# Weight slabs, gate columns and the low-rank gate stored in the order in which they are loaded

## What was changed

The host stores each slab as 128 rows of 8 by 512 floats, so that one SBUF partition reads one row of 16 KB, where the kernel before reads 8 pieces of 2 KB for it. The gate columns of both layers become one tensor, one row of 1536 B for each partition, read by one DMA; before, four DMAs read pieces of 32 and 64 B. The low-rank gate is one DMA in place of two. The order of the loads and all that is computed stay the same.

```diff
@@ build @@
-    w_in_d = din("w_in", [DEPTH, D, D_IN])
+    w_d = din("w_slabs", [DEPTH, NSLAB, 128, KC, 512])
+    w8_d = din("w8_t", [128, DEPTH, KC, 24])
...
-    w2_d = din("gla_gate_w2", [DEPTH, 16, 256])
+    w2_d = din("gla_gate_w2_t", [16, DEPTH, 256])
...
-    w_out_d = din("w_out", [DEPTH, D, D])
@@ pool_prog @@
             def load_w(l, s):
-                if s < WO0_:
-                    src = w_in_d[l].rearrange("(k p) c -> p k c", p=128)[:, :, SLAB_COLS[s]:SLAB_COLS[s] + 512]
-                else:
-                    src = w_out_d[l].rearrange("(k p) c -> p k c", p=128)[:, :, (s - WO0_) * 512:(s - WO0_ + 1) * 512]
-                e.dma_start(out=w_slab(l, s), in_=src).then_inc(w_in[(NSLAB * l + s) % NSLOT], 16)
+                e.dma_start(out=w_slab(l, s), in_=w_d[l, s]).then_inc(w_in[(NSLAB * l + s) % NSLOT], 16)
...
-                e.wait_ge(S["w8_in"], 32 * DEPTH)
+                e.wait_ge(S["w8_in"], 16)
...
-            for l in layers:
-                wl = w_in_d[l].rearrange("(k p) c -> p k c", p=128)
-                e.dma_start(out=w8[:, l, :, 0:8], in_=wl[:, :, 2048:2056]).then_inc(S["w8_in"], 16)
-                e.dma_start(out=w8[:, l, :, 8:24], in_=wl[:, :, 3592:3608]).then_inc(S["w8_in"], 16)
-                e.dma_start(out=w2[:, l, :], in_=w2_d[l]).then_inc(S["w2_in"], 16)
+            e.dma_start(out=w8[:], in_=w8_d).then_inc(S["w8_in"], 16)
+            e.dma_start(out=w2[:], in_=w2_d).then_inc(S["w2_in"], 16)
             load_w(0, GQK_)
@@ pe_prog @@
                     if it == -2:
-                        e.wait_ge(S["w8_in"], 32 * DEPTH)
+                        e.wait_ge(S["w8_in"], 16)
...
                     if it == -2:
-                        e.wait_ge(S["w2_in"], 16 * DEPTH)
+                        e.wait_ge(S["w2_in"], 16)
@@ _prep_inputs (on the host) @@
+    w_in = np.asarray(inputs["w_in"], dtype=np.float32).reshape(DEPTH, KC, 128, D_IN).transpose(0, 2, 1, 3)
+    w_out = np.asarray(inputs["w_out"], dtype=np.float32).reshape(DEPTH, KC, 128, D).transpose(0, 2, 1, 3)
+    slabs = [w_in[..., c:c + 512] for c in SLAB_COLS] + [w_out[..., 0:512], w_out[..., 512:1024]]
+    w8 = np.concatenate([w_in[..., 2048:2056], w_in[..., 3592:3608]], axis=-1)
...
+        "w_slabs": f(np.stack(slabs, axis=1)),
+        "w8_t": f(w8.transpose(1, 0, 2, 3)),
...
+        "gla_gate_w2_t": f(np.asarray(inputs["gla_gate_w2"]).transpose(1, 0, 2)),
```

More of the change, by code:

```diff
@@ L1227, in _prep_inputs @@
     f = lambda a: np.ascontiguousarray(np.asarray(a, dtype=np.float32))
+    w_in = np.asarray(inputs["w_in"], dtype=np.float32).reshape(DEPTH, KC, 128, D_IN).transpose(0, 2, 1, 3)
+    w_out = np.asarray(inputs["w_out"], dtype=np.float32).reshape(DEPTH, KC, 128, D).transpose(0, 2, 1, 3)
+    slabs = [w_in[..., c:c + 512] for c in SLAB_COLS] + [w_out[..., 0:512], w_out[..., 512:1024]]
+    w8 = np.concatenate([w_in[..., 2048:2056], w_in[..., 3592:3608]], axis=-1)
     return {
         "x": f(inputs["x"][b]),
-        "w_in": f(inputs["w_in"]),
+        "w_slabs": f(np.stack(slabs, axis=1)),
+        "w8_t": f(w8.transpose(1, 0, 2, 3)),
         "conv_wt": f(np.asarray(inputs["conv_w"]).reshape(DEPTH, 4, 12, 128).transpose(3, 0, 2, 1)),
@@ L1233, in _prep_inputs @@
         "dn_dt_bias": f(inputs["dn_dt_bias"]),
-        "gla_gate_w2": f(inputs["gla_gate_w2"]),
+        "gla_gate_w2_t": f(np.asarray(inputs["gla_gate_w2"]).transpose(1, 0, 2)),
         "gate_b_t": f(np.asarray(inputs["gla_gate_b"]).reshape(DEPTH, 2, 128).transpose(2, 0, 1)),
         "norm_g_t": f(np.stack([np.asarray(inputs["dn_norm_g"]).T, np.asarray(inputs["gla_norm_g"]).T], axis=1)),
-        "w_out": f(inputs["w_out"]),
         "ln_g": f(inputs["ln_g"]),
```

## The computation

```python
def hybrid_layer(x, w_in, conv_w, dn_a_log, dn_dt_bias, gla_gate_w2, ..., w_out, ln_g, ln_b):
    proj = jnp.einsum("btd,de->bte", x, w_in)          # w_in: (1024, 3608) per layer
    (dn_q, dn_k, dn_v, dn_z, dn_b, dn_a,               # 512, 512, 512, 512, 4, 4 columns
     g_q, g_k, g_v, g_z, g_r) = _split(proj, IN_SIZES) # 256, 256, 512, 512, 16 columns
    dn_qkv = jax.nn.silu(causal_short_conv(concat([dn_q, dn_k, dn_v]), conv_w))
    ...                                                # delta rule, chunks of 64
    gate_logits = jnp.einsum("btr,re->bte", g_r, gla_gate_w2) + gla_gate_b
    ...                                                # gated linear attention, chunks of 16
    y = jnp.einsum("bte,ed->btd", concat([o_dn, o_gla]), w_out)
    return layer_norm(DEEPNORM_ALPHA * x + y, ln_g, ln_b)
```

## The kernel as it stood

| | before |
|---|---|
| time, median of 3 runs | 1255.39 us (1251.92 to 1293.09) |
| profiled execution, its own time | 1259.05 us |
| span of its slowest core (core 3) | 1257.5 us |
| spans of all 8 cores | 1248.8 to 1257.5 us |
| busy: PE / PEld / DVE / ACT / POOL | 88% / 64% / 54% / 53% / 45% |
| DMA packets, bytes | 38292, 66.32 MB; 25264 under 2 KB, of these 6800 under 512 B |
| GpSimd's queue (q0) | 27552 packets, 27.38 MB, 17.0% of the time of 16 DMA engines |

### One profiled run, no edit

One profiled execution on the slowest core, in us unless ns is written; L12 is line 12 of the kernel. 1 busy time (PEld: TensorE's weight loads), 2 busy tenths in 40 slices (PEclk: granted clock), 3 DMA queues, 4 the chain that ended last, 5 costly groups with the idle time before them and its releaser, 6 DMA issues.

```text
span 1257.5 us, 50392 instructions; the slowest of 8 cores (1248.8 to 1257.5 us)
## 1 busy us (share of the span) xinstructions
PE 1106.8 (88%) x19824; PEld 810.8 (64%) x19824; DVE 673.3 (54%) x1546; ACT 669.0 (53%) x1909; POOL 559.6 (45%) x875
## 2 busy tenths in 40 slices
PE   3578998989899998999998898999989899998773
PEld 3457766767676776666666676676767677676541
DVE  0134555565565646664554564655565565556554
ACT  1336556555555565555564556555555655655442
POOL 9433444445444453454454453453545344444222
PEclk9789999999999999999999999999999999999886
DMA  9995011111011111166164211111111011111110
GB/s 121 159 165 76 11 44 45 44 37 45 11 45 44 45 45 36 45 92 97 44 98 83 51 55 28 45 44 44 37 44 32 15 36 36 36 36 36 36 36 34
DMA packets 38292, 66.32 MB, mean 53 GB/s; under 512 B 6800, under 2 KB 25264, under 8 KB 38064
## 3 DMA queue, kind: packets, MB, share of 16 engines
q0 software_dynamic: 27552, 27.38, 17.0%
q1 hardware_dynamic: 10512, 35.72, 8.3%
HBM read 73.69 MB, written 16.78 MB: 72 GB/s over the span
## 4 chain that ended last, share of the span: by engine, by line
PE 65%; ACT 13%; issue 10%; DVE 8%; DMA 2%; POOL 2%; ACTq 0%; DVEq 0%; POOLq 0%
PE A L518 43%; PE I L518 13%; DMA w<-w_in 2%; ACT L866 2%; PE P L518 2%; DVE V L1025 2%; PE RO L518 2%; ACT og L866 2%; ACT ET L866 1%; ACT gA L866 1%; PE A L843 1%; PE RA L518 1%; PE TB L802 1%; DVE gB L1135 1%; DVE S L1028 1%
## 5 line engine op out<-in xcount | busy, mean ns | idle before, releaser
L518 PE MATMUL A<-xT,w 128*128 128x256 bf16 (+1 forms) x2176 | 277.2, 276 | 28.0 <-DMA w<-w_in 15.4
L518 PEld LDWEIGHTS A<-xT,w 128*128 128x128 bf16 (+1 forms) x2176 | 200.1, 98 | 66.3 <-issue 38.5
L518 PE MATMUL A<-w,xT 128*128 128x512 bf16 (+1 forms) x1024 | 196.4, 330 | 8.0 <-issue 3.3
L288 POOL TENSOR_TENSOR dgw<-ident,convw 128x1024 fp32r<-128x1024 f32 x96 | 182.0, 1896 | 0.0
L518 PEld LDWEIGHTS A<-w,xT 128*128 128x128 bf16 x1024 | 80.5, 98 | 82.8 <-issue 13.0
L518 PE MATMUL A<-raw,dgw 128*128 128x256 f32 x768 | 116.5, 295 | 12.5 <-issue 6.7
L518 PE MATMUL A<-w,oT 128*128 128x512 bf16 x512 | 123.6, 385 | 3.6 <-ACT oT L866 2.6
L518 PE MATMUL I<-V 32*32 32x32 f32 (+1 forms) x7168 | 102.6, 203 | 27.2 <-DVE V L1025 19.8
L518 PEld LDWEIGHTS I<-V 32*32 32x32 f32 x7168 | 87.6, 109 | 47.3 <-issue 39.2
L518 PEld LDWEIGHTS A<-raw,dgw 128*128 128x128 f32 x768 | 99.2, 192 | 19.3 <-issue 17.7
L1028 DVE SCALAR_TENSOR_TENSOR xr<-xr,A 128x512 f32<-128x512 f32 x64 | 44.0, 687 | 104.3 <-PE A L518 104.3
(11 more groups left out here) (179 smaller groups left out, 2353.3 us busy)
## 6 DMA issues: line engine op xcount, KB each, us to landing
xr<-x SPq DMA_DIRECT2D x32, 512.0 KB, 3.8
w<-w_in POOLq DMA_DIRECT2D x14, 1024.0 KB, 25.1
xa<-x POOLq DMA_DIRECT2D x32, 256.0 KB, 3.9
x<-xr SPq DMA_DIRECT2D x16, 512.0 KB, 2.9
y<-xr SPq DMA_DIRECT2D x16, 512.0 KB, 2.6
w<-w_out POOLq DMA_DIRECT2D x4, 1024.0 KB, 37.3
lng<-ln_g SPq DMA_DIRECT2D x2, 512.0 KB, 7.8
lnb<-ln_b SPq DMA_DIRECT2D x2, 512.0 KB, 9.7
```

Source lines behind the costliest of these rows:

```text
L288: return e.tensor_tensor(out=out, in0=in0, in1=in1, op=op)
L518: return e.matmul(out, lhsT=lhsT, rhs=rhs, start=start, stop=stop)
```

## Forecast, written ahead of the run

TensorE, 88% busy, was taken to set the pace over most of the span, weight transfers only in the lead-in; 8 + 1.5 + 2 + 1 = 12.5 us, from 1255.4 to 1243 us, range 1231 to 1255.

## Timing with the edit

Run time stayed within half a per cent, down by 0.45%.

The kernel after takes 1248.10 us (median; 1246.93 and up), the kernel before 1254.56 us over the same number of executions. The ratio is 0.9955, with a 95% interval of 0.9941 to 0.9968: 5.6 us less (4.0 to 7.4), where 12.5 us were forecast.

A forecast was written before the change was run, and what follows sets the result against it.

The forecast's parts named there:

- The wait of 8.08 us: Lead-in, before the 16-column gate matmul: gate columns land soon after slab V, before 34.8 us, so nearly all 8.08 us goes.
- The small pieces: Lead-in: four gate transfers, 4096 of 5296 packets under 512 B, cut the rate to 93 and 98 GB/s over some 6.5 us.
- Slab K: Lead-in, where slab K ends 7.33 us of TensorE idling at 19.62: expected 1 to 2 us sooner, 1.5 in the sum.
- The clock: After the gate-column wait: granted clock 0.56 for 12.54 us; a shorter wait gives back perhaps 2 us.
- the stall on "issue": Lead-in, amid the transfers: TensorE stood on "issue" for 4.12 us, of which 1 us was counted as gain.
- The lead: From lead-in to end: later slabs come earlier too and TensorE's queue only shifts, so the lead should be kept.
- 16 KB rows holding instruction fetches up: Rival: x rows and instruction fetches queue behind slabs; six stalls like 4.12 us cost 25, about 1268 us; no separate chance.

## Afterwards

### Why the prediction was right in direction and twice too large

The direction and the place were right: the gain is made in the lead-in, where the loads set the pace, and the main cause of the 5.6 us is that the gate columns land 6 to 7 us sooner (the matmul on them, below the gate matmul, started at 40.1 and 41.5 us in two executions of the kernel before and at 34.2 us after, mean of 8 cores). Most of what reached the end belongs to the gate transfers: changed alone they gave 3.5 us (2.0 to 5.0), the slab rows alone 1.0 us (-0.4 to 2.5). Iteration 0 is the first whole iteration behind the lead-in; its start measures the lead that was won. The forecast of 12.5 us failed in its sizes and in one rival that it set aside.

**The wait of 8.08 us was to go almost whole.** This was the largest term and it was mis-sized twice. First, 8.08 us was one core of one execution; the mean of its cores was 6.45, that of another execution of the same kernel 4.53. The page shows the slowest core, and the mean span of that execution was 1251.9 us where 24 others averaged 1247.2. Second, 2.81 us of the wait remained, for the gate columns still stood behind slab V in the queue. With the two gate transfers moved ahead of slab V, the wait was gone, iteration 0 started 3.0 us earlier, and the time was 1244.0 us, 4 us less again. So the wait itself gave back 1.7 to 3.6 us, not 8. The gate columns landed about where the prediction put them, before 34.8 us (the gate matmul started at 34.2 us on the mean, 35.3 on the slowest core); but TensorE was there at 31.4 on the mean, 3.7 to 4.2 us sooner than before. The sum added slab K's gain to the whole wait, though an earlier arrival makes the wait longer when the landing does not move with it: 9.5 us were summed up to this matmul, and 5.9 to 7.3 came.

**The small pieces were to be the cause.** They were under half of the lead, and most of the time. In the records the 4096 gate pieces took 27 to 29 ns each on the mean, 7.1 us of all 16 DMA engines. On core 3 they passed from 31.6 to 42.2 us before and the 128 rows, with the gate transfers changed alone, from 30.4 to 35.6; GpSimd had issued them all by 13 us, so the landing hung on the transfers and not on their issue. The gate transfers changed alone brought iteration 0 forward by 2.7 to 4.0 us of 7.1 to 8.5 (against two executions of the kernel before) and the time down by 3.5 us of 5.6. The Trainium skill, in "DMA: Bandwidth & Descriptors", section Specifications, gives 512 B as the least size for line rate; the trace agrees in direction, 117 GB/s while the pieces passed and 156 without them.

**Slab K was to come 1 to 2 us sooner from larger rows.** That was right for slab K (0.7 to 1.5 us), though not from the rows it was read from: the stretches at 187 to 253 GB/s also carried 2.1 MB on SyncE's queue, in rows of 4 KB that were written as float32, without a conversion. The 16 KB rows raised the rate while slabs K, Q and V passed from about 152 to about 168 GB/s. With the slab rows changed alone, iteration 0 started 3.5 to 4.8 us earlier, more than the 1.5 that the sum held for them.

GpSimd's issuing took less time too, which no term held. The timeline of GpSimd before, the fourth slab's issue and the first convolution weights:

```profile
13.19 1.00 POOL L307 DMA_DIRECT2D w<-w_in  x1
...
24.36 1.96 POOL L288 TENSOR_TENSOR dgw<-ident,convw 128x1024 fp32r<-128x1024 f32 x1
```

and after:

```profile
8.54 0.57 POOL L303 DMA_DIRECT2D w<-w_slabs  x1
...
21.07 1.90 POOL L288 TENSOR_TENSOR dgw<-ident,convw 128x1024 fp32r<-128x1024 f32 x1
```

An issue takes 0.57 us in place of 1.00, and there are four fewer, so the convolution weights are ready 3.3 us sooner, and a wait of TensorE on GpSimd before the first convolution is gone, which before was this row:

```profile
26.79 1.18 PE L518 MATMUL A<-raw,dgw 128*128 128x256 f32 x8 [1.95 <-POOL raw L388]
```

With the gate transfers changed alone these weights were begun as early (20.83 us), but TensorE was then at the gate matmul at 33.2 us on the mean, for it now waited for slab Q. With the slab rows changed alone it was there at 31.9, and with both at 31.4. So the larger part of its earlier arrival needed the faster slabs.

**The clock was to give 2 us, the stall on "issue" 1 us.** Behind the start of the gate matmul the granted clock rose from 0.56 to 0.74, but the way from there to iteration 0 shortened only from 21.2 to 20.0 us, since it runs through other engines. One wait in it, on GpSimd's scaling of the gate columns, is 3.2 us in both kernels, first before and then after:

```profile
49.45 0.36 PE L518 MATMUL A<-w,xT 128*128 128x8 bf16 x8 [3.21 <-POOL w L336]
```
```profile
41.88 0.35 PE L511 MATMUL A<-w,xT 128*128 128x8 bf16 x8 [3.22 <-POOL w L332]
```

The stalls on "issue" gave nothing back: over iteration 0 TensorE stood on it for 5.1 and 4.7 us in two executions before and for 5.6 after (mean of 8 cores). Together the lead at iteration 0 was 7.1 to 8.5 us where 12.5 were summed.

**The lead was to be kept to the end.** A lead won by order is: with the gate transfers ahead of slab V the end moved by as much as iteration 0 did, or more. But the 16 KB rows take some back where slabs pass under running work. Iteration 0 took 38.4 to 39.0 us on the mean of the cores in the three kernels with 16 KB rows throughout, and 37.3 to 38.2 in four executions in which the slabs that pass there had small pieces; the three iterations around the change of layers (14 to 16), where the second layer's slabs pass, took 115.1 to 116.6 against 114.3 to 115.5. That is 1.1 us and 0.9 us between the group means, and in the second stretch the groups overlap. With the slab rows alone changed, all of the lead was gone at the end: a lead of 3.5 to 4.8 us at iteration 0, and a time ratio of 0.9992 (0.9980 to 1.0003). With 16 KB rows kept for the first four slabs and small pieces for the rest, the lead stayed and the mean span was 1242.0 us, against 1242.9 and 1243.6 in two series of the kernel after.

**The rival was 16 KB rows holding instruction fetches up.** It was priced at 25 us and put aside; it is there at a small scale. TensorE's idle time on "issue" before the delta-rule matmuls rose by about 0.8 us in each of the two stretches, and fell back with the small pieces (1.86 to 0.95 us in iteration 0). Over all of TensorE's matmuls it rose by 0.8 and 0.5 us, the larger part of the 1.1 and 0.9 us and not all. Three such stalls on one core of the kernel after (to 71.77, 78.13 and 85.00 us) ended 2.3 to 2.5 us after a 16 KB packet of the instruction queue had started (at 69.5, 75.8 and 82.5), and so did most: of the stalls over 1.5 us behind the first 50 us, on all 8 cores, 25 of 30 after and 26 of 28 before ended 2.2 to 2.6 us after such a packet's start, while one starts only every 7.6 us or so. So "issue" is here a wait for instructions, in both kernels. In the lead-in's records of the slowest core a slab's packet takes 778 ns after and 129 ns before. The Trainium skill, in "DMA: Bandwidth & Descriptors", section Queues, rings and completion order, has each DMA engine take turns between queues by whole packets; longer stalls beside longer rows agree with that in direction, though a packet there is several descriptors and need not be one record of this profile. That the waiting in the DMA engine is the link was argued, not measured: no record shows how long an instruction packet stood in its queue.

The sum as it turned out: 7.1 to 8.5 us of lead, less 2.0, is 5.1 to 6.5, and 5.6 was timed. By the mean span of all cores the gain is smaller, 3.6 us (1247.2 to 1243.6) and, in a series with both kernels side by side, 4.5 (1247.4 to 1242.9); what lies between the lead and that end beyond the two stretches stays open, since each lead rests on one or two executions. Against the second execution of the kernel before alone, whose mean span of 1247.9 us was nearly the usual one, little is left over: a lead of 7.1 us, less 1.3 in iteration 0 and 2.3 in iterations 14 to 16, is 3.5.

### What to carry to other kernels

Size a wait from the mean of the cores, and of more than one execution where there is one; the slowest core's page overstated it here. Two waits in a row are not added when the second ends with a transfer whose landing does not hang on the first: ask when that transfer lands and what stands before it in its queue, and move a small load that is needed early ahead of a large one that is needed late, which was worth 4 us here at no cost. Long rows made the slabs land sooner where TensorE waited for them, but beside running work they can lengthen TensorE's waits for instructions, so read the stretches where loads pass under work as well as the one where they are waited for.

### What the runs showed of the hardware

Slab loads with a conversion from float32 to bf16, with some x loads between them, ran at about 152 GB/s (bytes written, 150 and 154 in two kernels) in pieces of 2 KB and at about 168 (165 and 172) in rows of 16 KB, only 11% more. GpSimd took 0.5 to 0.6 us to issue one slab in rows of 16 KB and 0.9 to 1.0 us in pieces of 2 KB. Pieces of 16 and 32 B (as written) took 27 to 29 ns each, 7.1 us of 16 DMA engines for 4096 of them. Most stalls of TensorE on "issue" of over 1.5 us ended 2.2 to 2.6 us after an instruction packet of 16 KB began, and the time so lost was longer while 16 KB rows passed.
